# GpSimd makes the low part of two of the sixteen weight tiles of every second-layer unit

**Trace summary.** The page is one execution under the profiler, slowest core; times in us unless marked ns, Lnnn a source line. Parts: engine busy times, 40 slices in busy tenths (PEclk is TensorE's granted clock), DMA queues, the critical chain, the costliest instruction groups (busy, mean ns, idle before and its releaser), DMA issues. The chain is left out here.

```text
span 911.4 us, 19300 instructions; the slowest of 8 cores (894.3 to 911.4 us)
## 1 busy us (share of the span) xinstructions
PE 818.4 (90%) x8225; PEld 672.1 (74%) x8225; DVE 537.9 (59%) x747; ACT 590.2 (65%) x911; POOL 190.7 (21%) x147
## 2 busy tenths in 40 slices
PE   3679999999999999999999998998998797889775
PEld 1347788977787977788977787666997596677665
DVE  3894746413846321857323855016887688999586
ACT  4666686836595835586746695514666579888585
POOL 0680311200311110212110310001898620000000
PEclk9999999999999997999999999957999699999799
DMA  9905677472578361388362569602987458999570
GB/s 261 326 31 182 225 260 243 166 241 93 181 236 285 138 248 65 147 278 301 133 258 93 183 233 301 229 26 69 311 282 286 162 203 271 320 342 338 224 279 27
DMA packets 29813, 193.13 MB, mean 212 GB/s; under 512 B 3308, under 2 KB 5484, under 8 KB 7680
## 3 DMA queue, kind: packets, MB, share of 16 engines
q1 hardware_dynamic: 29312, 190.19, 61.1%
q0 software_dynamic: 416, 1.70, 0.6%
HBM read 186.46 MB, written 5.93 MB: 211 GB/s over the span
## 5 line engine op out<-in xcount | busy, mean ns | idle before, releaser
L534 PE MATMUL PB<-H,w_hi_t 128*128 128x266 f16 (+1 forms) x1376 | 368.6, 268 | 5.3 <-ACT AR L932 3.2
L535 PE MATMUL PB<-H,w_hi_t 128*128 128x266 f16 (+1 forms) x1376 | 370.3, 269 | 0.0
L536 PE MATMUL PB<-H,w_lo_t 128*128 128x266 f16 (+1 forms) x1376 | 367.1, 267 | 0.0
L872 ACT ACTIVATE junk<-raw 128x2048 bf16<-128x2048 f32 x114 | 217.5, 1908 | 81.4 <-DMA raw<-in_w 78.7
L534 PEld LDWEIGHTS PB<-H,w_hi_t 128*128 128x128 f16 x1376 | 137.8, 100 | 26.4 <-issue 7.5
L1271 DVE SCALAR_TENSOR_TENSOR w_lo_t<-raw,SCL,w_hi_t 128x2048 f16<-128x2048 f32 x66 | 155.3, 2392 | 2.4 <-ACT w_hi_t L884 1.3
L536 PEld LDWEIGHTS PB<-H,w_lo_t 128*128 128x128 f16 x1376 | 136.8, 99 | 14.4
L535 PEld LDWEIGHTS PB<-H,w_hi_t 128*128 128x128 f16 x1376 | 135.3, 98 | 14.5
L1598 POOL TENSOR_SCALAR SCL<-SCL,XS 128x1 f32<-128x1 f32 x28 | 36.6, 1307 | 444.3 <-DVE SCL L1218 444.3
L508 PE MATMUL PB<-AR,w_hi_t 128*128 128x68 f16 x768 | 80.6, 197 | 18.2 <-DVE w_lo_t L1271 14.3
L884 ACT ACTIVATE w_hi_t<-raw,SCL 128x2048 f16<-128x2048 f32 x33 | 66.0, 2000 | 45.1 <-DVE SCL L1218 44.9
(11 more groups left out here) (224 smaller groups left out, 1275.0 us busy)
## 6 DMA issues: line engine op xcount, KB each, us to landing
raw<-in_w SPq DMA_DIRECT2D x144, 1024.0 KB, 10.0
H<-in_w SPq DMA_DIRECT2D x24, 1024.0 KB, 10.4
AR<-in_xT SPq DMA_DIRECT2D x4, 1064.0 KB, 12.4
AR<-in_s SPq DMA_DIRECT2D x4, 512.0 KB, 5.8
out_state_prompt<-AR SPq DMA_DIRECT2D x4, 512.0 KB, 10.7
out_state_sample<-AR SPq DMA_DIRECT2D x4, 512.0 KB, 11.5
AR<-in_xT SPq DMA_DIRECT2D x1, 1568.0 KB, 8.8
CST<-in_consts SPq DMA_DIRECT2D x1, 940.0 KB, 22.8
```

The source lines that it names most:

```text
L534: mm(bank, w_high, high, start=(k == 0), stop=False)
L535: mm(bank, w_high, low, start=False, stop=False)
L536: last = mm(bank, w_low, high, start=False, stop=(k == NK - 1))
L872: A(junk[:], x, ACT.Square, accum_out=sums).then_inc(w_stat, 1)
```

**Old kernel.**

| what | value |
|---|---|
| median of 3 runs | 932.82 us (912.99 to 1008.92) |
| the profiled execution's time | 913.52 us |
| its span on the slowest core, core 3 | 911.4 us |
| PE busy | 818.4 us (90%) |
| DVE busy | 537.9 us (59%) |
| ACT busy | 590.2 us (65%) |
| POOL busy | 190.7 us (21%) |
| DMA | 193.13 MB, mean 212 GB/s |
| second layer's multiplications (lines 508 to 510) | 768 of each, from 752 us to 905 us |

**Task.**

```python
def swa_layer(x, k, v, norm_w, w_in, sinks, w_out, attend):
    B, L, _ = x.shape
    h = rmsnorm(x, norm_w)
    q, gate = jnp.split(h @ w_in, [Q_WIDTH], axis=-1)      # 2048 -> 2048 + 2048
    o = attend(q.reshape(B, L, N_Q_HEADS, HEAD_DIM), k, v, sinks)
    o = o.reshape(B, L, Q_WIDTH)
    return x + (o * jax.nn.silu(gate)) @ w_out             # 2048 -> 2048
```

**Patch.** For each second-layer unit VectorE's second piece covers tiles 8 to 13. GpSimd makes tiles 14 and 15 in two instructions: it scales the raw weights in place, then subtracts the high part. TensorE waits for these before tile 14 of the first column tile, and the load into a slot waits for them too. GpSimd's work waits, as VectorE's does, for the projection of unit u - 2 and for ScalarE's second piece.

```diff
+BY_POOL = slice(NK - 2, NK)
...
 # SyncE, before it loads into a slot
                     sp.wait_ge(*((w_stat, 2 * TURN[before] + 2) if squares else (w_ready, 2 * before + 2)))
+                    if EARLY[before] and not squares:
+                        sp.wait_ge(w_lo_pool, before - U_B + 1)
...
 # TensorE, second layer
                         for k in range(piece * NK // 2, (piece + 1) * NK // 2):
+                            if c == 0 and k == BY_POOL.start:
+                                pe.wait_ge(w_lo_pool, u - U_B + 1)
...
 # VectorE, split(u), piece c
+                    if c and EARLY[u]:
+                        ks = slice(ks.start, BY_POOL.start)
                     STT(out=w_lo_t[:, u % 2, ks, :], in0=source[:, ks, :], scalar=scl(u, 0), in1=w_hi_t[:, u % 2, ks, :],
                         op0=ALU.mult, op1=ALU.subtract).then_inc(w_ready, 1)
...
 # GpSimd
             G.dma_start(O_["keys"], kdup[0:HD, :, :]).then_inc(small_out, 16)
+            def low_part(u):
+                pool.wait_ge(proj_done, LAST[u - 2] + 1)
+                pool.wait_ge(w_hi, HIGH_BEFORE[u] + 2)
+                w = RAWS[SLOT[PLACE[u, False]]][:, BY_POOL, :]
+                G.tensor_scalar(w, w, scl(u, 0), None, ALU.mult).then_inc(w_pool_step, 1)
+                pool.wait_ge(w_pool_step, u - U_B + 1)
+                G.tensor_tensor(w_lo_t[:, u % 2, BY_POOL, :], w, w_hi_t[:, u % 2, BY_POOL, :], ALU.subtract).then_inc(w_lo_pool, 1)
+            low_part(U_B)
+            low_part(U_B + 1)
             pool.wait_ge(vt_kept, 12)
             G.dma_start(O_["values"], Vt2).then_inc(small_out, 16)
             G.dma_start(O_["values_new"], Vs[0:DT, :]).then_inc(small_out, 16)
+            for u in range(U_B + 2, NU):
+                low_part(u)
```

More of the change, by code:

```diff
@@ L354, in build @@
         w_hi, w_hi_dve, w_ready, us_ready = sem("w_hi"), sem("w_hi_dve"), sem("w_ready"), sem("us_ready")
+        w_lo_pool, w_pool_step = sem("w_lo_pool"), sem("w_pool_step")
         proj_done, bank_free = sem("proj_done"), sems("bank_free", BANKS)
```

**Effect.** The kernel now needs 0.93% more time.

The kernel after the change took 922.85 us at the median of 8 runs, the kernel before 913.43 us in the same comparison; the ratio is 1.0093, 95% interval 1.0055 to 1.0131. That is 0.9% slower, some 8.5 us. All medians here are of all runs, while the ratios compare only runs in the faster of two states that the chip shows whatever the kernel, so a ratio is not the quotient of its medians. The profiled executions took 922.36 us (slowest core 7, span 920.6 us) and 913.52 us before (core 3, 911.4 us).

What follows compares the result with a forecast made beforehand. VectorE, the fullest engine through most of the second layer, was taken as the bound; 15 attention units at 0.35 to 0.4 us gave 5 to 6 us, counted as 4, so 913.5 us became 909, range 901 to 924.

Steps and rivals of the forecast that it cites:

- VectorE bounds the attention units: Second layer: VectorE is the fullest engine, 29.2 and 29.3 of 30 us, against 25.7 and 25.6 for TensorE.
- A saving of 4 to 6 us: Attention units: 15 at 0.35 to 0.4 us each give 5 to 6 us, counted as 4 us.
- the allowance for the other engines: Attention units: ScalarE's high parts and TensorE's own 25.6 us come close behind, so 5 to 6 us counts as 4.
- 15 attention units: Second layer: the number of units taken to save, at 0.35 to 0.4 us each.
- Nothing to be had in the output units: Output units: VectorE idles 0.62 us until ScalarE's next high part; a loop through ScalarE sets 5.5 us, so no gain.
- Of the 0.59 us that a short piece saves VectorE per unit, 0.2 are lost again to GpSimd working beside it: Second-layer units: busy GpSimd costs VectorE 0.15 us on some 1.5 instructions a unit, about 0.2 of the 0.59 saved.
- GpSimd has the time: Second-layer units: idle GpSimd's two passes of 128x512 take about 3.4 us, which fits into 5.5 us per unit.
- The way named to the slower side: 24 units: late GpSimd stops TensorE at tile 14 about 0.7 us each, VectorE gives nothing back; about 930 us. Over 2% slower: 0.06.

**Why the prediction was wrong.**

**The main cause.** The change is slower because GpSimd's two passes over the SBUF hold up VectorE, which has little time to spare in the attention units. In these units VectorE's own instructions grew from 93.9 to 102.2 us of busy time on the mean core, and the units from 111.6 to 118.5 us. Four further kernels show it. GpSimd's passes alone, on words that nobody waits for, made the kernel 1.8% slower. The short piece alone, with GpSimd idle and nobody making the low parts of tiles 14 and 15, made it 0.6% faster. Both together, without any wait for GpSimd and with its passes on spare words, made it 1.05% slower, as the change did with its waits (0.93%). With the short piece, all waits kept and GpSimd filling words instead of reading, nothing was lost: 0.3% faster, with an interval from 0.8% faster to 0.15% slower.

**VectorE bounds the attention units: right, more so for losses than for savings.** It was busy 29.2 and 29.5 of 30 us in the kernel after too. With the passes alone 16.4 us more of VectorE's work made the stage 13.2 us longer; with the short piece alone 8.0 us less made it 3.8 us shorter, and VectorE's idle time rose from 17.7 to 21.9 us.

**A saving of 4 to 6 us: that size, but by luck.** The prediction came to 5 to 6 us after it had taken 0.2 us a unit off for GpSimd's disturbance, and to 4 because ScalarE and TensorE come close behind. The short piece alone, with no disturbance at all, gained 5.7 us by the times and 4.8 in the second layer by the traces, so the allowance for the other engines was too small. It also counted 15 attention units where there are 16; after the first VectorE waits 4 us for ScalarE.

**Nothing to be had in the output units, where VectorE waits for ScalarE anyway: right for the steady ones of the change.** There the second piece ended 0.37 us earlier, and the wait for ScalarE's next high part grew from 0.62 to 0.99 us; the period stayed 5.50 us.

**Of the 0.59 us that a short piece saves VectorE per unit, 0.2 are lost again to GpSimd working beside it: the step that failed.** The size was wrong, and with it the sign. With short pieces VectorE was busy 85.9 us in the attention units beside an idle GpSimd and 102.2 beside the passes: 16.3 us in 16 units, 1.0 us a unit lost against 0.5 saved. The estimate took the median stretch of one kind of instruction, 2.50 for 2.35 us, from a stretch of the first layer, and applied it to 1.5 low pieces a unit. Three things were missing. The new passes (1.55 and 1.15 us undisturbed) are longer than the 128x196 instructions that GpSimd ran in that stretch of the first layer (0.63 to 1.17 us). The low pieces stretched more: 15 short ones and 15 full ones took 68.2 us on the slowest core, 6 us more than their own 1.80 and 2.35 us would sum to; the longest in the row read from the first layer, 2.68 us, had hinted at it. And VectorE's tiny instructions were left out: an addition of two elements went from 0.155 to 0.63 us at the mean, a copy of 64x8 from 0.164 to 0.352. An addition that meets GpSimd's subtraction loses what is left of it, whatever its own length: on the eight cores 21 of those that sum up two elements did, and took 1.11 us where 1.10 us of the subtraction were left. In the short and full pieces, the copies, additions and scalings together that is 6 + 9 = 15 us on the slowest core.

The Trainium skill has the rule on its page "SBUF — State Buffer", section "Who interferes with whom": VectorE and GpSimd share one pair of ports, a VectorE instruction with two inputs in SBUF contends with a GpSimd instruction that reads SBUF but not with one that only writes, and the later one blocks until the other is done. The traces agree on GpSimd's subtraction, which reads two tiles (an addition of 0.155 us alone took 1.12 us and ended 0.03 us after it), and on fills (0.156 us beside them). They do not agree on GpSimd's scaling, which reads one: 52 two-input instructions of two elements that started while it was shown running took 0.16 us at the median, as alone, and short low pieces lost 0.26 of the 1.33 us that were left of a scaling, where they lost 0.75 of the 0.94 us that were left of a subtraction (means over the eight cores). Why the scaling does less is open; the profile's spans of GpSimd are rough, and no run had one pass without the other.

**GpSimd has the time: right, and beside the point.** Undisturbed its passes took 1.55 and 1.15 us, less than the 3.4 us that were counted. Beside VectorE they took 3.69 and 2.69 us at the longest and 4.0 us together at the mean, still less than the 5.5 us of a unit.

**The way named to the slower side, TensorE stopping at tile 14 in every unit and VectorE giving nothing back: the first half mostly not so, the second true.** TensorE waited for GpSimd ten times, 4.7 us in total, and lost time only in the first output unit, 2.4 us on the mean core. Taking all waits for GpSimd away left the attention units at 118.4 us, against 118.5 in the change and 111.6 before. VectorE's work there got 8.3 us longer in place of shorter. ScalarE waited for no weights, so the later loads cost nothing that the traces show.

**What to carry to other kernels.**

Before work moves to GpSimd from a full VectorE, look at what VectorE does in the same stretch. Here its instructions that read two SBUF tiles, and its copies, could stand for the rest of a GpSimd subtraction, however small they were; row maxima and instructions with one input in a bank kept their length (0.346 us for 0.349, 0.351 for 0.354, 0.286 for 0.286). Price the loss per instruction that meets a pass, not as a few per cent of a long one. To see quickly whether a helper engine can be had for free, run its work on spare words that nobody waits for: here that alone cost 1.8%.

**What the runs showed of the hardware.**

GpSimd's filling of 128x512 words (0.526 us each, six in a row) left VectorE's two-input instructions at their own length (1.81 and 0.156 us), but stretched the one-input scaling of 128x192 from 0.317 to 0.404 us and the copy of 64x8 from 0.164 to 0.212. The blocking goes both ways: a GpSimd scaling that began 0.01 us after a full low piece of 2.35 us took 3.69 us, where the shortest took 1.55. The output units have a slack that hides a loss of VectorE until it is used up: with full pieces and the passes beside them the stage took 40.1 us for 37.6, with the short piece and the same passes 37.6.
